# Copies of conv outputs with halves swapped, issued from GpSimd's queue instead of SyncE's, in an eight-core hybrid decoder step

### What is the reference?

```python
proj = u @ w_in                       # 1024 -> 2576 columns
q, k, v, g_gla, z_lr, x_rg, g_rg = jnp.split(proj, IN_SPLITS, axis=-1)
...
xc, buf_new = causal_conv(x_rg, conv_buf, rg_conv_w, rg_conv_b)
...
# rg_lru: 8 blocks of 64 channels
xb = xc.reshape(B, T, RG_BLOCKS, RG_BLOCK_W)
r = jax.nn.sigmoid(jnp.einsum('btnc,ncd->btnd', xb, w_a).reshape(B, T, RG_WIDTH) + b_a)
i = jax.nn.sigmoid(jnp.einsum('btnc,ncd->btnd', xb, w_x).reshape(B, T, RG_WIDTH) + b_x)
...
h = a_t * h + u_t
```

### What does the change do?

The eight copies are issued by GpSimd, with the same waits and the same semaphores, in the order c = 0 to 3, after GpSimd's constants and ahead of its part in the layer norms. In SyncE's queue the weight tiles that stood behind a copy now wait for their own condition alone: tile 3 and tile 4 for the sixth unit of projection, and tiles 8 and 9 for the sixteenth.

```diff
@@ SyncE
-            def swap(c):
-
-                b = c % 2
-                sp.wait_ge(conv_ready, c + 1)
-                if c >= 2:
-                    sp.wait_ge(gates_done, NCH * (c - 1))
-                sp.dma_start(xs[b][0:64, :], xc[b][64:128, :]).then_inc(swapped[b], 16)
-                sp.dma_start(xs[b][64:128, :], xc[b][0:64, :]).then_inc(swapped[b], 16)
...
-            swap(0)
             tile(3)
             tile(4)
-            swap(1)
             tile(5)
             tile(6)
-            swap(2)
             tile(7)
-            swap(3)
             for n in range(8, N_TILES):
                 tile(n)
@@ GpSimd
             pool.memset(sc[:, :, :], 0.0).then_inc(sc_cleared, 1)
+            for c in range(4):
+                b = c % 2
+                pool.wait_ge(conv_ready, c + 1)
+                if c >= 2:
+                    pool.wait_ge(gates_done, NCH * (c - 1))
+                pool.dma_start(xs[b][0:64, :], xc[b][64:128, :]).then_inc(swapped[b], 16)
+                pool.dma_start(xs[b][64:128, :], xc[b][0:64, :]).then_inc(swapped[b], 16)
```

### What did one profiled run look like?

How to read it: one execution, slowest core, us unless ns; L and a number is a source line. 1 busy time by engine, 2 the same in 40 slices (tenths; PEclk the granted TensorE clock), 3 DMA queues, 4 the chain that set the end, 5 groups by cost and what they waited for, 6 DMA issues and landing times.

```text
span 312.7 us, 5507 instructions; the slowest of 8 cores (309.5 to 312.7 us)
## 1 busy us (share of the span) xinstructions
PE 295.8 (95%) x2368; PEld 278.6 (89%) x2368; DVE 137.3 (44%) x263; ACT 120.9 (39%) x209; POOL 15.1 (5%) x37
## 2 busy tenths in 40 slices
PE   8499999999998999999999999999999999999990
PEld 7387788799988978999999999999999999999980
DVE  2354576999997793547612781000000000002115
ACT  3344759988267756531681250000000002000113
POOL 1003000000000000000001330000000000000203
PEclk9979999999999999999999999999999999999997
DMA  6997005404138944999658867989888898960002
GB/s 130 246 291 234 6 20 184 137 0 137 34 100 270 298 175 143 300 319 343 241 153 271 269 247 231 300 278 280 272 282 278 291 296 276 297 197 2 0 2 71
DMA packets 12760, 61.75 MB, mean 197 GB/s; under 512 B 1728, under 2 KB 3392, under 8 KB 7104
## 3 DMA queue, kind: packets, MB, share of 16 engines
q1 hardware_dynamic: 12736, 61.40, 62.3%
HBM read 58.44 MB, written 0.84 MB: 190 GB/s over the span
## 4 chain that ended last, share of the span: by engine, by line
PE 85%; DVE 6%; ACT 3%; DMA 3%; SPq 1%; issue 1%; ACTq 0%; DVEq 0%
PE ps L802 25%; PE ps L845 13%; PE ps L678 8%; PE ps L494 8%; PE ps L495 7%; PE ps L496 7%; DMA x<-xt 3%; PE ps L794 3%; PE ps L562 3%; PE ps L517 1%; PE ps L597 1%; PE ps L667 1%; PE ps L542 1%; PE ps L752 1%; PE ps L598 1%; PE ps L599 1%
## 5 line engine op out<-in xcount | busy, mean ns | idle before, releaser
L802 PE MATMUL ps<-x,slot 128*128 128x136 f32 x672 | 78.1, 279 | 0.4 <-ACT x L1090 0.4
L802 PEld LDWEIGHTS ps<-x,slot 128*128 128x128 f32 x672 | 77.9, 190 | 0.6 <-ACT x L1090 0.6
L494 PE MATMUL ps<-x_hl,hi 128*128 128x344 f32 x144 | 49.2, 342 | 5.5 <-DVE x_hl L1113 4.6
L495 PE MATMUL ps<-x_hl,hi 128*128 128x344 f32 x144 | 46.6, 324 | 0.0
L496 PE MATMUL ps<-x_hl,lo 128*128 128x344 f32 x144 | 46.6, 323 | 0.0
L845 PE MATMUL ps<-hid,slot 128*128 128x136 f32 x352 | 41.3, 279 | 0.0
L845 PEld LDWEIGHTS ps<-hid,slot 128*128 128x128 f32 x352 | 41.0, 190 | 0.0
L494 PEld LDWEIGHTS ps<-x_hl,hi 128*128 128x128 f32 x144 | 27.6, 192 | 13.2 <-DVE x_hl L1113 5.4
L1431 DVE TENSOR_TENSOR hid<-sl,ps 128x136 f32<-128x136 f32 x21 | 6.2, 297 | 68.6 <-PE ps L802 68.2
L1102 ACT ACTIVATE sl<-ps 128x136 f32<-128x136 f32 x21 | 6.0, 284 | 67.4 <-PE ps L802 67.4
L495 PEld LDWEIGHTS ps<-x_hl,hi 128*128 128x128 f32 x144 | 27.6, 192 | 0.3
(11 more groups left out here) (220 smaller groups left out, 369.2 us busy)
## 6 DMA issues: line engine op xcount, KB each, us to landing
slot<-stream SPq DMA_DIRECT2D x44, 1024.0 KB, 6.6
raw<-xn SPq DMA_DIRECT2D x7, 512.0 KB, 6.4
x<-xt SPq DMA_DIRECT2D x7, 344.0 KB, 9.4
xs<-xc SPq DMA_DIRECT2D x8, 259.0 KB, 3.8
raw<-wt SPq DMA_DIRECT2D x4, 512.0 KB, 5.7
x<-xt SPq DMA_DIRECT2D x2, 688.0 KB, 14.4
raw<-w_in SPq DMA_DIRECT2D x3, 256.0 KB, 8.6
x_own<-xo SPq DMA_DIRECT2D x1, 544.0 KB, 16.8
```

The costliest lines, as they stand in the source:

```text
L494: pe.matmul(out, high, xh[k][:, c, :], start=(c == 0), stop=False)
L495: pe.matmul(out, high, xl[k][:, c, :], start=False, stop=False)
L802: return pe.matmul(ps[2 * m + f % 2][:, 0:W], weight(B_GU + (2 * f + m) * KC + c), x1[:, c, :], start=(c == 0), stop=(c == KC - 1))
```

### How long did it take before?

| what | value |
|---|---|
| time of the profiled execution | 314.51 us |
| its span on the slowest core, the profiled one | 312.7 us |
| spans of the eight cores | 309.5 to 312.7 us |
| PE busy | 295.8 us (95%) |
| DVE, ACT busy | 137.3 us (44%), 120.9 us (39%) |
| POOL busy | 15.1 us (5%) |
| chain that ended last | PE 85%, DVE 6%, ACT 3%, DMA 3% |
| the DMA queue of SyncE (q1) | 12736 packets, 61.40 MB, 62.3% of 16 engines' span |
| copies `xs<-xc` | 8 DMAs of 259.0 KB, 3.8 us from issue to landing |

### What was predicted before the run?

TensorE was taken to bound the stretch; 1.5 to 3 us of first-pair lateness less 0.5 us slack gave 1 to 2.5 us idle, moving the end about 1.7 us to 317.3 us, range 315.2 to 320.5.

### Faster or slower?

Slower: a run takes 0.98% more time than it did.

The changed kernel takes 318.46 us (median of 11 runs), the kernel before 315.84 us on the same chip. The ratio is 1.0098, with a 95% interval of 1.0069 to 1.0128: slower by about 1%, or 3.1 us by the ratio. In some executions of either kernel the cores of one die run at a lower clock and take longer, and the ratio is formed without these; the medians of all runs differ by 2.6 us.

What follows compares the result with a forecast made beforehand.

Steps and rivals of the forecast that it cites:

- Nothing to gain from freeing SyncE's queue: Weight tiles in SyncE's queue: no TensorE wait names one, so issuing them earlier has almost nothing to give.
- First pair critical, second pair hidden behind it: First gate products: first pair of copies has about 0.5 us of slack; second pair's lateness is hidden as TensorE arrives later.
- 1 to 2 us for sharing the DMA engines with the tiles: First pair of copies: tiles 3 and 4, now issued ahead, put 1 MB in flight beside it, costing 1 to 2 us.
- 0.5 to 1 us for GpSimd's own issuing: First pair of copies: GpSimd issuing both itself takes 0.5 to 1 us more than SyncE's issues of about 0.5 us each.
- A sum of about 1.7 us, 317.3 us: End of kernel: first pair's 1.5 to 3 us less 0.5 us slack moves the end by about 1.7 us.
- One core's sum for the slowest core's time: Whole kernel: 1 to 2.5 us of idle TensorE at the first pair, taken to move the end by about 1.7 us.

### Why the prediction had the direction and main cause right, and missed two terms

The main cause of the loss is the order of transfers: freed of the waits for the convolution, SyncE issues weight tiles 3 and 4, 1 MB, about 2 us ahead of the first pair of copies (halves of the convolution's output, needed by TensorE's first gate product), and the copies land late. In the changed kernel TensorE waited 0.8 to 3.0 us for them on the eight cores of the profiled execution. With the tiles held until the first pair had landed, and all copies still issued by GpSimd, that wait was gone and the ratio to the kernel before fell from 1.0098 (1.0069 to 1.0128) to 1.0005 (0.9968 to 1.0041). With SyncE issuing the copies behind the same tiles the ratio was 1.0070 (1.0025 to 1.0115).

- **Nothing to gain from freeing SyncE's queue.** It was argued that no wait of TensorE named a weight tile. Right: from the second channel group's gates on, the cores take 254.2 to 254.3 us to the end in the changed kernel's profile. Before, four of eight took the same, and the others 255.9 to 256.0, with a stretch at half clock near 152 us that the changed kernel showed too in a second execution.
- **First pair critical, second pair hidden behind it.** Right. The first pair had about half a microsecond of slack; in the changed kernel the second pair, issued at 53.26 us on the profiled core, was needed at 61.8 us and nobody waited for it.
- **1 to 2 us for sharing the DMA engines with the tiles.** Right in kind, but this term varies by core, and its reason was put wrongly. The later copy of the pair landed 4.6 to 6.8 us after its issue instead of 3.7 to 3.9, and from first issue to product the pair took 5.4 to 7.6 us instead of 4.8. The copies were said to have had the DMA engines alone before. They had not: in the kernel before, on the profiled core, SyncE began to issue the same two tiles at 46.34 us, 0.6 us behind the second copy, which landed only near 49.5. With the tiles held until the pair had landed, so that it really was alone, its copies took 3.2 to 3.8 us each, against 3.2 to 3.9 before. So tiles right behind the copies cost them 0.1 us or so here; what cost was tiles ahead of them. The Trainium skill, DMA: Bandwidth & Descriptors, section "Issuing engines are not separate DMA queues", says that transfers from any engine run on the same 16 DMA engines and interleave. By that rule a queue of their own does not shield the copies from the tiles. The traces agree: issued behind the same tiles, the pair took 5.4 to 7.6 us from its own queue and 5.7 to 8.2 us from the tiles' queue.
- **0.5 to 1 us for GpSimd's own issuing.** Too high; it measured about 0.2 us. GpSimd's first issue begins 0.30 us after the convolution ends, SyncE's 0.03 us. With the tiles held, each copy of the first pair landed 3.2 to 3.8 us after its own issue, and the pair about 4.6 us after the end of the convolution, against 4.4 with SyncE. TensorE did not wait for that pair: it reached its first gate product at the same distance from the convolution in both kernels, about 4.85 us. The Trainium skill, DMA: Bandwidth & Descriptors, section Specifications, gives about 1 us to the first byte on GpSimd's path and 0.6 us on the other. From issue to landing no run here shows that difference; from the end of the convolution to the landing of the pair the traces show 0.2 us.
- **A sum of about 1.7 us, 317.3 us.** Too small; measured 3.1 us by the ratio. Two terms were missing. First, TensorE's clock: on two of eight cores of the profiled execution the granted clock fell to half behind a wait of about 3 us, and the next stretch to the following gate product took 4.14 and 3.85 us instead of 2.82. Of the 4.2 us that the slowest core lost from its first issue to the second channel group, about 2.8 us came ahead of the first gate product and 1.4 us behind it, where the clock was the lower one. Second, a cost outside every core's span: the time stood 2.3 to 2.4 us over the longest span at the median wherever GpSimd issued copies, and 1.76 us where it issued none; a kernel with one late pair on GpSimd, which nobody waited for, showed 2.34 us. That 317.3 us came as near as it did is in part luck: the 0.5 to 1 us put down to GpSimd's issuing stood in for a cost of 0.6 us that lies elsewhere.
- **One core's sum for the slowest core's time.** The sum was made for one core and a middling wait. The metric is the slowest of eight, and the cores with long waits and the lower clock lose most: issue to second channel group took 17.5 and 17.6 us on those two, 13.9 to 14.7 on the others, and 13.4 on all before. The longest span grew by 3.3 us from the one profile to the other, while the shortest did not grow. These are single executions, and the first issue alone lay anywhere from 40.4 to 45.2 us on the eight cores before. Why the same order of tiles and copies costs one core 0.6 us and another 2.8 us is open.

With SyncE issuing the copies behind the tiles (+0.70% of 315.8 us, 2.2 us) and the 0.6 us outside the spans the two parts add up to 2.8 us, against the 3.1 us measured; the intervals are wider than what remains. How much of the 2.2 us is wait and how much the lower clock was not separated in time at the end: the run with products of constants ahead of the wait kept the full clock on every core in this stage, but gave too few times for a ratio.

### What carries over to other kernels?

A queue's blocking waits also set the order in which transfers reach the shared DMA engines: before moving a small, urgent copy out of a queue, look at which bulk loads stood behind it and will now go ahead, and hold those by a wait of their own if the copy has little slack. In this case that wait took the ratio back to 1.0005. Size a late transfer by the worst core, with what TensorE's clock may lose behind the idle time, not by a median of one core. And compare the time with the longest span: the 0.6 us of this case lay outside it, on no row of the trace.

### What was not expected of the hardware?

- Copies issued by GpSimd came with 0.6 us more of time outside the spans (2.34 against 1.76 us at the median), the same for one pair of copies as for four. The trace has no row for it, so what happens in it is open.
- Two tiles of 512 KB issued 0.6 us behind a pair of copies left its landing at 3.2 to 3.9 us, as without them (3.2 to 3.8); issued about 2 us ahead, they put the later copy at 4.6 to 6.8 us, with that spread between the cores of one execution.
- Once issued, and with the tiles held, GpSimd's copies of 259 KB were as fast as SyncE's: the first pair landed in 3.2 to 3.8 us against 3.2 to 3.9, with a first issue of 0.72 us and later ones of about 0.5.
- A wait of 2.6 us left TensorE's clock at 1.00 on one core, and one of 2.4 us was followed by a window at 0.58 on another, in the same execution.
